# Pool branch placed inside the attention heads without its copy in DRAM; memory rows loaded and normed in the last head

### What is the reference?

```python
def multiscale_pool(u, w_group, scale):      # windows 2, 4, 8, 16 over 4 channel groups
    ...
        outs.append((hi - lo) / count - uf[:, :, g])      # trailing mean minus the token
    pooled = jnp.stack(outs, axis=2).astype(u.dtype)
    y = jnp.einsum('bsgc,gcd->bsgd', pooled, w_group).reshape(B, S, POOL_WIDTH)
    return y * scale
...
        xn = rmsnorm(h, norm_mix_g[l])
        proj = xn @ w_in[l]
        u = proj[..., :POOL_WIDTH]                        # then q, k, v: 1024 columns each
        y_a = multiscale_pool(u, w_pool_group[l], pool_scale[l]) @ w_a_proj[l]
        y_b = diff_attention(q, k, v, rel_bias, lam, lambda_init, subln_g[l]) @ w_b_proj[l]
        gates = jax.nn.sigmoid(xn @ w_gate[l] + b_gate[l])
        h = h + (g_a * y_a + g_b * y_b) @ w_out[l]
        h = h + cross_attention(rmsnorm(h, norm_cross_g[l]), rmsnorm(mem, norm_mem_g[l]),
                                w_cq[l], w_ckv[l], w_co[l])
        h = h + jnp.square(jax.nn.relu(rmsnorm(h, norm_mlp_g[l]) @ w_ff1[l])) @ w_ff2[l]
    return rmsnorm(h, final_norm_g)
```

### What does the change do?

Where the pool branch and the memory rows are handled.

The trailing sums are no longer stored and loaded. In heads 1 and 3 GpSimd makes sums of two 128-channel tiles at a time for two groups, VectorE makes the mean minus the token in a small SBUF tile, ScalarE and VectorE split it, and TensorE multiplies it by one unit of w_in, alternating with the products of the values. In head 5 the transposes of u and the group products (mix) stand between the value products, in head 6 the transposes of the result, and in head 7 the projection with w_a_proj. The keys of cross-attention (ck), of which two of four column blocks stood in the last head, now follow it: one behind the last head, the others around the output and query projections. The memory rows are loaded when head 6 has made its last keys, and are normed and transposed in head 7. Raw weight buffer 4 is used from the units of the fourth value pair on, not the second. The splits into extra buffers begin at the last gate. The order of the stages, without most of the address and engine code:

```diff
+U_AT = {1: 0, 3: 1}
+MIX_AT = 5
...
+        if h in U_AT:
+            wide(("u", U_AT[h]), "w_in", 0, U_AT[h] * HALF)
+        if h == MIX_AT:
+            for i in range(2):
+                _units(("mix", i), "w_pool_group", i * HALF, 0, 4, 1)
     gate_units(HEADS - 1)
+    for i in range(2):
+        wide(("a", i), "w_a_proj", 0, i * HALF)
 
     def ck_units(c):
         _units(("ck", c), "w_ckv", 0, c * CDH, 4, 2)
 
     ck_units(0)
+    for i in range(2):
+        wide(("b", i), "w_b_proj", 0, i * HALF)
+    _pair("out", "w_out")
     ck_units(1)
-    for g in range(GROUPS):
-        _units(("u", g), "w_in", 0, g * CDH, 4, 2)
-    wide(("b", 0), "w_b_proj", 0, 0)
-    for i in range(2):
-        _units(("mix", i), "w_pool_group", i * HALF, 0, 4, 1)
-    wide(("b", 1), "w_b_proj", 0, HALF)
-    _pair("a", "w_a_proj")
+    _pair("cq", "w_cq")
     ck_units(2)
-    _pair("out", "w_out")
     ck_units(3)
-    _pair("cq", "w_cq")
     for i in range(2):
         wide(("cv", i), "w_ckv", 0, D + i * HALF)
     _pair("co", "w_co")
...
     linear("q", 0, hi=2)
-    for i in range(4):
-        _transposes("mem", i, bank=(6, 7, 2, 6)[i], high=False)
...
         if last:
-            ck_steps(0, banks=(0, 1))
+            _place(("a", 0), 0)
+            linear("a", 0)
         else:
             k_part(h + 1, 0, 1)
             k_part(h + 1, 1, 0)
         for i in range(2):
             _transposes("probs", h, i, high=False)
         if last:
-            ck_steps(1, hi=1, banks=(2, 3))
+            _place(("a", 1), 1)
+            linear("a", 1, hi=2)
         else:
             k_part(h + 1, 1, 1)
-        _place(("attend", h), 1 if last else 3)
+        _place(("attend", h), 3)
         _step("attend", h)
         if last:
-            ck_steps(1, lo=1)
+            for i in range(4):
+                _transposes("mem", i)
+            linear("a", 1, lo=2)
...
+            if h == HEADS - 2:
+                for i in range(2):
+                    _transposes("mixed", i)
             gate_steps(h)
...
-            if h % 2:
+            if h in U_AT:
+                u = U_AT[h]
                 for j in range(4):
                     v_job((h + 1) // 2, j)
-    _turn[0] = 0
...
+                    if j == 0:
+                        for gl in range(2):
+                            _place(("u", u, "group", gl), 3 - gl)
+                    linear("u", u, lo=j, hi=j + 1)
+            elif h == MIX_AT:
+                v_job((h + 1) // 2, 0)
+                for i in range(2):
+                    _transposes("u cols", i)
+                for j in range(1, 4):
+                    v_job((h + 1) // 2, j)
+                    if j < 3:
+                        _place(("mix", j - 1), 3)
+                        _step("mix", j - 1, units=[FIRST[("mix", j - 1)]])
...
@@ -378,20 +388,21 @@
 
 END = len(UNITS)
 
-HIGH_ACT = FIRST["ck", 1]
+HIGH_ACT = FIRST["a", 0]
 HIGH_AHEAD = 2
 RAW_POOLS = [
     (0, 4, 0, END, None),
-    (4, 1, FIRST["v", 1], END, ("scores", 1, 0)),
-    (5, 2, FIRST["ck", 1] + 1, END, ("gate", HEADS - 1, 1)),
+    (4, 1, FIRST["v", 3], END, ("u", 1, 3)),
+    (5, 2, FIRST["a", 0] + 4, END, ("gate", HEADS - 1, 1)),
     (7, 1, FIRST["b", 1], END, ("heads", 1)),
-    (8, 2, FIRST["ck", 3], END, ("merged", 1)),
-    (10, 4, FIRST["b", 0], FIRST["cv", 0] + 4, ("attend", HEADS - 1)),
...
 ]
...
-    (4, 4, FIRST["b", 0] + 2, FIRST["up", 0] + 8, ("u", GROUPS - 1, 1)),
...
@@ -702,45 +696,19 @@
                 src = row_scratch[h:h + 1, 0:1]
                 sp.dma_start(BT[:], bass.AP(src.tensor, src.offset, [[1, P], [1, S]])).then_inc(bias_loaded, 16)
 
-            def store_pooled(n):
-
-                half, g = divmod(n, GROUPS)
...
-            for i in range(2):
-                sp.dma_start(MN[:, i, :], t["mem"][0, i * P:(i + 1) * P, :]).then_inc(mem_loaded, 16)
-            for n in range(4):
-                store_pooled(n)
-            load_units(7, 11)
-            for n in range(4, 6):
-                store_pooled(n)
-            load_units(11, split_before_bias(0))
-            store_pooled(6)
+            load_units(4, split_before_bias(0))
             load_bias(1)
-            store_pooled(7)
             sp.wait_ge(bias_stored, 16)
             sp.dma_start(GATE[:], t["b_gate"][0].partition_broadcast(P)).then_inc(gate_bias_loaded, 16)
             for h in range(1, HEADS):
                 if h > 1:
                     load_bias(h)
-                loaded = split_before_bias(h - 1)
-                if h == HEADS - 1:
-                    load_units(loaded, loaded + 4)
-                    loaded += 4
-                    sp.wait_ge(tensor_done, DONE["k", h, 0, 1])
-                    for i in range(2):
-
-                        sp.wait_ge(pooled_stored[i], 16 * GROUPS)
-                    sp.dma_start(PL[:].rearrange("p g k c -> p (g k c)"), pooled_scratch).then_inc(pooled_loaded, 16)
-                load_units(loaded, split_before_bias(h))
-
+                load_units(split_before_bias(h - 1), split_before_bias(h))
+
+            sp.wait_ge(tensor_done, DONE["k", HEADS - 1, 1, 1])
+            for i in range(2):
...
@@ -771,20 +739,20 @@
                 pool.wait_ge(bias_loaded, 16 * (h + 1))
                 nc.gpsimd.tensor_tensor(BT[:], BT[:], MASK[:], ALU.add).then_inc(bias_ready, 1)
 
-            def windows(lo, hi):
-
-
-                for n in range(lo, hi):
-                    half, g = divmod(n, GROUPS)
-                    x = XR[:, 4 * half:4 * half + 4, :]
+            def windows(i, j):
+
+                n = 4 * i + j
+                x = XR[:, 2 * j:2 * j + 2, :]
+                done = 2 * j if i == 0 else 8 + 4 * j
+                for g in range(2 * i + 2):
                     src, dst = (x, WA, WB, WA)[g], (WA, WB, WA, WB)[g]
                     w = 1 << g
                     width = XW - 2 * w + 1
-                    if n >= 2:
-
-                        pool.wait_ge(pooled, n - 1)
-                    if n:
-                        pool.wait_ge(window, n)
+                    if g < 2 and n:
+
+                        pool.wait_ge(pooled, 2 * n - 1 + g)
+                    if done + g:
+                        pool.wait_ge(window, done + g)
                     nc.gpsimd.tensor_tensor(dst[:, :, 0:width], src[:, :, 0:width], src[:, :, w:w + width],
                                             ALU.add).then_inc(window, 1)
...
 
+            high_parts(4, split_before_bias(0))
             pool.wait_ge(own_t, 3)
-            windows(0, 2)
-            high_parts(4, 5)
-            windows(2, 6)
-            high_parts(5, 11)
-            windows(6, 2 * GROUPS)
-            high_parts(11, split_before_bias(0))
             for h in range(1, HEADS):
                 mask_bias(h)
-                high_parts(split_before_bias(h - 1), split_before_bias(h) if h < HEADS - 1 else HIGH_ACT)
+                lo, hi = split_before_bias(h - 1), split_before_bias(h) if h < HEADS - 1 else HIGH_ACT
+                if h - 1 in U_AT:
+                    u = U_AT[h - 1]
+                    for j in range(4):
+                        first = FIRST["u", u] + j
+                        high_parts(first - 1 if j else lo, first)
+                        windows(u, j)
+                    high_parts(first, hi)
+                else:
...
-            for i in range(4):
-                transposes(("mem", i), [MN[:, m, k * P:(k + 1) * P] for k in (2 * i, 2 * i + 1) for m in range(2)])
             half("q", 0, (XOH, XOL), lo=2)
             half("q", 1, (XOH, XOL), hi=1)
             q_heads(0)
             half("q", 1, (XOH, XOL), lo=1)
 
+            def u_part(i, j):
+                accs = [fill(what) if j == 0 else PS[BANK[what][0]] for what in (("u", i, "group", gl) for gl in range(2))]
+                pe.wait_ge(pooled_lo, 4 * i + j + 1)
+                wh, wl = unit(FIRST["u", i] + j)
+                n = j % 2
+                for gl in range(2):
+                    c = slice(gl * CDH, (gl + 1) * CDH)
+                    for k in range(2):
+                        ins = product(accs[gl][:, 0:CDH], PLH[:, n, gl, k, :], PLL[:, n, gl, k, :], wh[:, k, c],
...
@@ -1036,92 +1033,65 @@
                     probs_transposes(h, i)
                 k_part(h + 1, 1, 1)
                 attend(h)
+                if h == HEADS - 2:
+                    for i in range(2):
+                        wait_taken("mix", i)
...
+                if h in U_AT:
                     for j in range(4):
                         v_job((h + 1) // 2, j)
+                        u_part(U_AT[h], j)
+                elif h == MIX_AT:
+                    v_job((h + 1) // 2, 0)
+                    for i in range(2):
+                        u_transposes(i)
+                    for j in range(1, 4):
+                        v_job((h + 1) // 2, j)
+                        if j < 3:
+                            mix(j - 1)
             h = HEADS - 1
             scores(h, 0)
             gate(h)
```

(182 more changed lines are left out.)

377 lines of the change are left out of this document (135 added, 242 removed).

### What did one profiled run look like?

The page is one execution under the profiler, slowest core; times in us unless marked ns, Lnnn a source line. Parts: engine busy times, 40 slices in busy tenths (PEclk is TensorE's granted clock), DMA queues, the critical chain, the costliest instruction groups (busy, mean ns, idle before and its releaser), DMA issues.

```text
span 555.4 us, 7264 instructions; the slowest of 8 cores (539.9 to 555.4 us)
## 1 busy us (share of the span) xinstructions
PE 504.4 (91%) x2802; PEld 430.8 (78%) x2802; DVE 373.3 (67%) x446; ACT 288.1 (52%) x437; POOL 116.4 (21%) x77
## 2 busy tenths in 40 slices
PE   1989977999999999999997869999898898998995
PEld 0678954889988998889986868788687676886884
DVE  0886998777057704572177767989774488976895
ACT  1863642333143212331243888756775569978682
POOL 0599676243023401431141000000000000000000
PEclk9979988999999999999998979999999999998998
DMA  7947184854032700471089989979994599999981
GB/s 187 299 101 208 63 239 135 208 125 142 1 84 75 222 1 15 138 182 46 1 154 323 255 240 283 296 269 274 291 323 171 153 327 322 322 275 318 294 332 44
DMA packets 65378, 107.40 MB, mean 193 GB/s; under 512 B 3336, under 2 KB 25096, under 8 KB 65088
## 3 DMA queue, kind: packets, MB, share of 16 engines
q1 hardware_dynamic: 65200, 106.86, 65.5%
q10 hardware_dynamic: 144, 0.09, 0.1%
HBM read 104.27 MB, written 2.66 MB: 193 GB/s over the span
## 4 chain that ended last, share of the span: by engine, by line
PE 54%; DVE 16%; DMA 14%; ACT 9%; issue 4%; POOL 2%; SPq 0%; DVEq 0%; ACTq 0%; POOLq 0%
PE bank L844 16%; PE bank L846 15%; PE bank L845 15%; DVE w_lo L1549 6%; ACT w_hi L1218 3%; DMA w_raw<-in_w_in 3%; DMA w_raw<-in_w_ckv 3%; DMA w_raw<-in_w_ff 3%; PE transpose_banks L869 3%; DMA w_raw<-in_w_co 3%; DMA x_t<-in_x_keys_t 2%; POOL w_hi L767 1%; PE score_banks L906 1%; PE score_banks L907 1%; PE bank L922 1%
## 5 line engine op out<-in xcount | busy, mean ns | idle before, releaser
L1549 DVE TENSOR_TENSOR w_lo<-w_raw,w_hi 128x1024 fp32r<-128x1024 f32 x170 | 212.4, 1287 | 38.9 <-ACT w_hi L1218 19.9
L1218 ACT ACTIVATE w_hi<-w_raw 128x1024 fp32r<-128x1024 f32 x128 | 130.2, 1054 | 37.1 <-DMA w_raw<-in_w_ff 12.6
L767 POOL TENSOR_SCALAR w_hi<-w_raw 128x1024 fp32r<-128x1024 f32 x42 | 55.2, 1323 | 102.5 <-PE bank L846 63.5
L844 PE MATMUL bank<-w_hi,x_t_hi 128*128 128x256 f32 x256 | 74.6, 292 | 0.9 <-DVE w_lo L1549 0.9
L845 PE MATMUL bank<-w_lo,x_t_hi 128*128 128x256 f32 x256 | 73.6, 288 | 0.0
L846 PE MATMUL bank<-w_hi,x_t_lo 128*128 128x256 f32 x256 | 73.6, 287 | 0.0
L1673 DVE CUSTOM_DVE_ANT_0 scores<-score_banks,bias_tile 128x1024 f32<-128x1024 f32 x16 | 19.6, 1224 | 69.0 <-PE score_banks L907 69.0
L844 PE MATMUL bank<-x_t_hi,w_hi 128*128 128x512 f32 x128 | 52.5, 410 | 0.4 <-DVE w_lo L1549 0.3
L844 PEld LDWEIGHTS bank<-w_hi,x_t_hi 128*128 128x128 f32 x256 | 50.4, 197 | 1.9 <-DVE w_lo L1549 1.5
L844 PE MATMUL bank<-w_hi,act_t_hi 128*128 128x512 f32 (+1 forms) x120 | 47.6, 397 | 4.5 <-DVE act_t_lo L1851 3.0
L846 PE MATMUL bank<-x_t_hi,w_lo 128*128 128x512 f32 x128 | 51.1, 400 | 0.0
(11 more groups left out here) (216 smaller groups left out, 1038.2 us busy)
## 6 DMA issues: line engine op xcount, KB each, us to landing
w_raw<-in_w_ff SPq DMA_DIRECT2D x64, 512.0 KB, 14.0
w_raw<-in_w_in SPq DMA_DIRECT2D x32, 512.0 KB, 9.8
w_raw<-in_w_gate SPq DMA_DIRECT2D x16, 512.0 KB, 9.3
w_raw<-in_w_ckv SPq DMA_DIRECT2D x16, 512.0 KB, 14.8
x_t<-in_x_keys_t SPq DMA_DIRECT2D x8, 512.0 KB, 11.3
bias_tile<-row_scratch SPq DMA_DIRECT2D x8, 512.0 KB, 6.5
w_raw<-in_w_b_proj SPq DMA_DIRECT2D x8, 512.0 KB, 10.0
w_raw<-in_w_a_proj SPq DMA_DIRECT2D x8, 512.0 KB, 12.2
```

The costliest lines, as they stand in the source:

```text
L767: nc.gpsimd.tensor_scalar(WH[slot][:], WR[RAW[u][0]][:], 1.0, 1.0, ALU.mult, ALU.mult).then_inc(w_hi, 1)
L844: mm(acc, ah, bh, start=start, stop=False)
L1218: A(WH[slot][:], WR[RAW[high][0]][:], ACT.Copy).then_inc(w_hi_act, 1)
L1549: V.tensor_tensor(WL[slot][:], WR[RAW[split][0]][:], WH[slot][:].bitcast(F32), ALU.subtract).then_inc(w_lo, 1)
```

### What were the times without the change?

| What | us |
|---|---|
| median of three runs | 556.28 |
| profiled execution | 557.23 |
| span of its slowest core (core 6) | 555.4 |
| spans of the other cores | 539.9 to 554.6 |
| TensorE matmul busy | 504.4 (91%) |
| VectorE busy | 373.3 (67%) |
| ScalarE busy | 288.1 (52%) |
| GpSimd busy | 116.4 (21%) |

### What was expected?

TensorE paces the heads and waits for operands before and behind them. Winning 16 us of idle time and clock, less 7 us of stalls, gains about 9 us: 547 us, 8 times in 10 between 538 and 556 us.

### Did it help?

The kernel now needs 9.5% more time.

The change makes the kernel slower. It takes 608.8 us, median of 4 runs (605.8 to 610.9), beside 555.8 us for the kernel before on the same chip: 1.0952 times as long, 95% interval 1.0915 to 1.0990. The profiled execution has a span of 607.0 us on core 6, against 555.4 us before.

What follows compares the result with a forecast made beforehand.

Steps and rivals of the forecast that it cites:

- the rival I named, at 560 us: Heads 1 and 3 each 10 us longer, plus a new memory-row norm wait in head 7: 560 us; chance of slower 0.17.
- Ahead of the heads and in head 0, 7 us won: Before the heads and in head 0: sums, memory rows and stores go, weight units follow at once; 7 us of idle time won.
- The products of u and mix move and cancel: About 14.5 us of products and some 2 us of transposes move from behind the heads into them, with no net gain.
- Stalls of 2 to 4 us in each of heads 1 and 3: Value stretches: VectorE at about 24 us against TensorE's 26 us, with four raw buffers, stalls each head 2 to 4 us.
- VectorE, GpSimd and the four raw buffers pace heads 1 and 3: The rival's claim for heads 1 and 3: these set the pace, each head 10 us longer; chance of slower 0.17.
- 8 to 10 us won behind the heads, since the queue is less full, and 1 to 2 us lost there to the memory rows: Behind the heads, 2 MB sums and 4 MB u weights leave the queue: 8 to 10 us won; head 7 loses 1 to 2.
- the norm of these rows that the rival named: Head 7: the rival's claim that the memory rows' norm becomes a new wait, no separate size; chance of slower 0.17.

### Why was the prediction wrong?

I forecast 547 us, and the kernel took 608.8 us; the rival I named, at 560 us, was too small as well.

The main cause of the loss is the place of the pool branch in heads 1 and 3. GpSimd's sums, VectorE's means of two chunks, which hand one pair of buffers back and forth, and the splits of the weights form one chain between the end of the softmax and the products of values and of u, in queues that run in order. TensorE waited about 20 us in heads 1 and 3 for splits at the end of that chain, and the waits dropped its granted clock to 0.50, so that each first value product took 13.1 us where 5.75 us is normal, 3.2 us of it waiting and 4.2 us lost to the clock. Heads 1 and 3 grew by 39.5 us, of which 11.6 us are the products of u. With the sums and means left out and all else kept, the two heads took 21.1 us less and the kernel 586.3 us; with the means behind the value weights' splits and each product of u one value product later, all work kept, the kernel took 583.7 us and the two heads 97.9 us on a core where they had taken 121.7.

Point by point:

- *Ahead of the heads and in head 0, 7 us won.* Right in size: 4.9 and 1.4 us. No run takes the sums, the stores and the memory rows apart, and full DMA engines weren't the reason there: from 60 to 94 us of before they were busy for 0.58 of the time.
- *The products of u and mix move and cancel.* Half right. They cost what was forecast in the heads (about 1.45 us for each 12 matmuls of u), and heads 5 and 6 grew by 8.2 us, with mix, transposes and one wait of 2.9 us for the keys; but the stretch from head 7 on grew by 10.3 us in place of shrinking.
- *Stalls of 2 to 4 us in each of heads 1 and 3.* This is the step that failed. It added up busy time, about 24 us of VectorE against 26 us of TensorE in the value stretch, and found room. The room was there: VectorE was busy for 36 of 60 us in head 1 as it ran, and with the means and the products of u placed later the same work was done without most of the loss. What the sum left out was order. The work stood in the queue before the weights that TensorE needed next, and it could start only when GpSimd had sums to give. The stalls, with the clock that they cost, were about 28 us.
- *VectorE, GpSimd and the four raw buffers pace heads 1 and 3*, 10 us each, the rival at 560 us. The right place, a wrong size (17.4 and 22.2 us) and a wrong reason: it spoke of load. With the means and the products of u placed later the raw buffers were the same and VectorE and GpSimd were as busy there (73.1 and 47.3 us in the two heads, after 70.4 and 48.0 us), and the heads were only some 2 us longer than those of before with the 11.6 us of u.
- *8 to 10 us won behind the heads, since the queue is less full, and 1 to 2 us lost there to the memory rows.* Wrong. I read the full DMA queue of before as the limit, and in the changed kernel it is idle: 0.27 busy from 335 to 360 us, because SyncE stood 20.5 us at a buffer that is free only after head 7's attention, with other buffers free. ScalarE then stood at a split of weights that weren't there, ahead of the memory columns, and TensorE waited 9.7 us and, at the residual, 7.6 us. With only the buffers given to later units the kernel took 589.2 us, 19.6 us less, and the wait at the memory rows was 4.0 us: most of its 9.7 us came from the late loads, not from the norm of these rows that the rival named.

What isn't settled: even with these buffers the stretch from head 7 on, which lost some 16 us of work, is only 8.5 us shorter than before (252.9 us, against 261.4). In it the part up to the end of head 7's attention is 7.9 us longer than before, with 2.9 and 3.8 us of waits on the splits of w_a_proj. In the changed kernel VectorE idles 5.1 us there for the root of the memory rows' norm, ahead of such splits; that this norm makes the second wait was only read from the trace, not tried. Nor was a kernel tried with both the later products of u and the buffers given to later units, so it stays open whether the two together would bring it back to the time of before.

### What carries over to other kernels?

Work moved into a busy stretch has to be placed, not only fitted in: follow each in-order queue from the last operand that comes free to the next thing that the bounding engine needs, and count what stands between, waits on other engines included. A wait of TensorE costs more than its length when the clock falls behind it; here 20 us of waits cost 8 us more. After units are put in another order, look again at each buffer's condition: here one buffer that came free late held every load behind it in the queue for 20.5 us.

### What did the hardware show beyond that?

Some of VectorE's small operations grew when GpSimd worked beside them. The addition that patches 32 elements of the edge took 0.18 us while GpSimd stood idle (at 119.1 us of the run with GpSimd's sums ahead of the mask) and 1.02 us while GpSimd made a high part (117.6 us); a mean of 256 elements took 2.04 us beside GpSimd's mask addition (115.6 us), and 0.42 us while it stood idle (118.8 us). The Trainium skill's page "GPSIMD Engine Reference" (1. Specifications) says that GpSimd shares its SBUF interfaces with VectorE, with contention for VectorE instructions that have two SBUF inputs; both operations have two, and these durations agree.

Not every operation beside GpSimd grew. In the same run a mean that began at 122.1 us, just before a sum of GpSimd's (122.2 us), took 0.43 us; the slow ones began while GpSimd was at work (its mask addition from 115.0, its high part from 117.4 us) and ended within 0.3 us of its operation. This lengthened the chain of means in the changed kernel too; VectorE in its head 1:

```profile
119.98 0.42 DVE L1634 SCALAR_TENSOR_TENSOR pooled<-window_a,own_t 128x256 f32<-128x256 f32 x1 [3.60 <-POOL window_a L756]
...
126.13 1.22 DVE L1538 TENSOR_TENSOR w_lo<-w_raw,w_hi 128x1024 fp32r<-128x1024 f32 x1
```

The four groups of means take 6.15 us. By the group that ran beside an idle GpSimd in the run above (0.74 us from 118.76 us on) they would take about 3.0 us, so by this estimate up to some 3 us of TensorE's wait of 4.7 us in head 1 come from this slowing; no run tried it apart from the order.
